# The last expert of a mixture-of-experts trunk: down products by column halves, a final norm in pieces, another order in the router

**Profiler page.** One profiled execution on the slowest core, in us unless ns is written; L12 is line 12 of the kernel. 1 busy time (PEld: TensorE's weight loads), 2 busy tenths in 40 slices (PEclk: granted clock), 3 DMA queues, 4 the chain that ended last, 5 costly groups with the idle time before them and its releaser, 6 DMA issues.

```text
span 1409.4 us, 19049 instructions
## 1 busy us (share of the span) xinstructions
PE 1378.2 (98%) x6434; PEld 1137.1 (81%) x6434; DVE 1122.4 (80%) x1069; ACT 908.2 (64%) x867; POOL 178.9 (13%) x302
## 2 busy tenths in 40 slices
PE   8999999999989999999999999999999999999995
PEld 6878888878778888888888888888888888888883
DVE  6786555556788889888988988898898889889885
ACT  5755444447476767776676777677677766767772
POOL 1311000003211111111111111111111111111110
PEclk9999999999999999999999999999999999999997
DMA  9357556533559999999999999899899989989992
GB/s 303 111 165 269 179 180 206 200 119 110 166 175 359 373 334 365 362 371 337 352 369 336 370 359 368 325 364 374 328 371 363 368 327 357 378 325 373 359 336 75
DMA packets 199582, 417.83 MB, mean 296 GB/s; under 512 B 13132, under 2 KB 39860, under 8 KB 199540
## 3 DMA queue, kind: packets, MB, share of 16 engines
q1 hardware_dynamic: 163844, 287.99, 58.3%
q0 software_dynamic: 35504, 129.25, 24.1%
q10 hardware_dynamic: 192, 0.05, 0.0%
HBM read 416.21 MB, written 1.05 MB: 296 GB/s over the span
## 4 chain that ended last, share of the span: by engine, by line
PE 94%; DVE 2%; issue 2%; POOL 1%; ACT 1%; POOLq 0%; DVEq 0%; ACTq 0%
PE pb L1750 43%; PE pb L1771 21%; PE pb L1389 21%; PE pb L1711 2%; PE pb L1758 2%; PE pb L1725 1%; PE pb L1481 1%; DVE s13l L930 1%; PE pb L1405 1%; POOL arena L531 1%; PE pb L1615 0%; DVE arena L1113 0%; PE pb L1525 0%; PE pb L1395 0%; PE pb L1513 0%
## 5 line engine op out<-in xcount | busy, mean ns | idle before, releaser
L930 DVE TENSOR_TENSOR s13l<-w,s13h 128x2048 fp32r<-128x2048 f32 x269 | 614.6, 2285 | 22.0 <-ACT s13h L602 15.6
L602 ACT ACTIVATE s13h<-w 128x2048 fp32r<-128x2048 f32 x269 | 513.1, 1913 | 37.0 <-DMA w<-in_moe_w 36.0
L1750 PE MATMUL pb<-s13h,hT_h 128*128 128x512 f32 x896 | 355.2, 396 | 0.1
L1750 PE MATMUL pb<-s13h,hT_l 128*128 128x512 f32 x896 | 349.4, 390 | 0.0
L1750 PE MATMUL pb<-s13l,hT_h 128*128 128x512 f32 x896 | 349.0, 389 | 0.0
L936 DVE TENSOR_TENSOR s2l<-w,s2h 128x1024 fp32r<-128x1024 f32 x246 | 299.9, 1219 | 14.2 <-PE pb L1389 12.6
L609 ACT ACTIVATE s2h<-w 128x1024 fp32r<-128x1024 f32 x246 | 257.1, 1051 | 6.3 <-DMA w<-in_moe_w 6.3
L551 POOL DMA_DIRECT2D w<-in_moe_w x224 | 118.4, 529 | 901.6 <-DVE s2l L936 888.7
L1750 PEld LDWEIGHTS pb<-s13h,hT_l 128*128 128x128 f32 x896 | 168.1, 188 | 36.3
L1750 PEld LDWEIGHTS pb<-s13h,hT_h 128*128 128x128 f32 x896 | 168.4, 188 | 34.4 <-DVE s13l L930 0.7
L1750 PEld LDWEIGHTS pb<-s13l,hT_h 128*128 128x128 f32 x896 | 168.5, 188 | 33.5
(11 more groups left out here) (246 smaller groups left out, 1124.3 us busy)
## 6 DMA issues: line engine op xcount, KB each, us to landing
w<-in_moe_w SPq DMA_DIRECT2D x224, 1024.0 KB
w<-in_moe_w POOLq DMA_DIRECT2D x224, 512.0 KB, 6.6
w<-in_dense_w SPq DMA_DIRECT2D x40, 512.0 KB
w<-in_w_in SPq DMA_DIRECT2D x15, 1024.0 KB
w<-in_dense_w POOLq DMA_DIRECT2D x21, 512.0 KB, 5.6
w<-in_w_out SPq DMA_DIRECT2D x8, 1024.0 KB
w<-in_dense_w SPq DMA_DIRECT2D x4, 384.0 KB
x_sb<-in_x SPq DMA_DIRECT2D x2, 512.0 KB, 4.7
```

The source lines that it names most:

```text
L602: nc.scalar.activation(s13h[:, n % HI], w13_wide[n % R13], ACT.Copy).then_inc(w13_hi, 1)
L930: V.tensor_tensor(s13l[:, n % LO], w13_wide[n % R13], s13h[:, n % HI].bitcast(fp32), ALU.subtract).then_inc(w13_lo, 1)
L1750: ins = mm(pb[:, q // 2, :], y[:, x, :], v[:, k, :], start=x == 0 and i == 0, stop=x == KD - 1 and i == 2)
```

**Old kernel.**

- time of the runs, median: 1413.86 us
- the profiled execution: 1411.31 us, its span 1409.4 us
- busy in the span: TensorE, VectorE, ScalarE, GpSimd: 98%, 80%, 64%, 13%
- TensorE busy from 800 to 1300 us, granted clock: 500.00 of 500 us, 1.00
- TensorE busy from 1376 to 1409 us, granted clock: 16.73 of 33 us, 0.78
- granted clock from 390 to 400 us (router): 0.73
- an up item (12 matmuls), a down item (6 matmuls) in the chain: 2.72 us, 1.37 us
- DMA share and rate from 800 to 1300 us: 0.97, 356 GB/s

**Task.**

```python
def rmsnorm(x, g):
    xf = x.astype(jnp.float32)
    y = xf * lax.rsqrt(jnp.mean(xf * xf, axis=-1, keepdims=True) + EPS)
    return (y * g.astype(jnp.float32)).astype(x.dtype)

def swiglu(t, w1, w3, w2):
    return (jax.nn.silu(t @ w1.astype(t.dtype)) * (t @ w3.astype(t.dtype))) @ w2.astype(t.dtype)

def moe_ffn(h, w_router, w1, w3, w2):      # 8 experts, top 2, hidden 3584
    ...
    logits = (t @ w_router.astype(t.dtype)).astype(jnp.float32)
    top_v, top_i = lax.top_k(logits, TOP_K)
    gate = jax.nn.softmax(top_v, axis=-1)
    combine = jnp.sum(jax.nn.one_hot(top_i, N_EXPERTS, dtype=jnp.float32) * gate[..., None], axis=1)
    out = jnp.zeros_like(t)
    for e in range(N_EXPERTS):
        out = out + combine[:, e:e + 1].astype(t.dtype) * swiglu(t, w1[e], w3[e], w2[e])
    return out.reshape(B, S, D)

def reference(x, ...):
    for l in range(DEPTH):                 # l = 0: dense swiglu, l = 1: experts
        h = rmsnorm(x, mix_norm_g[l])
        x = x + hybrid_mixer(h, ...)
        h = rmsnorm(x, ffn_norm_g[l])
        ...
        x = x + moe_ffn(h, ...)
    return rmsnorm(x, final_norm_g)
```

**Patch.** SBUF tensors are allocated in another order, with 32 columns less in the shared arena. In the router, the first half of the logit product is issued before the transposes of the second half, and small unused matmuls (`warm`) are added. In the last expert, TensorE does the last three up items without a down item between them, then the held-back down items 20 to 23 with the last `turn` among them, and then the last four down items for the first half of the columns and after that for the second half. The low parts of down items 22, 24 and 25 go to up low-part buffers that are free by then, and the last block's transposed parts too, instead of to `eT_h` and `eT_l`. The scatter, the addition to x and the squares are done by halves of the columns; the final scaling is shared: GpSimd multiplies the first half by the gain, ScalarE by the root, VectorE does the second half.

```diff
@@ layout: order of the sb(...) calls, ARENA = 8896 -> 8864, new buffers
+        late_h = s13h[:, (W13_MOE + N13 - 4) % HI, 0, :].rearrange("p (b s) -> p b s", s=PASS)
+        late_l = s13l[:, (W13_MOE + N13 - 2) % LO, 0, :].rearrange("p (b s) -> p b s", s=PASS)
+        late2_l = s13l[:, (W13_MOE + N13 - 1) % LO].rearrange("p k f -> p (k f)").rearrange("p (m d) -> p m d", d=D)
+        late22_l = s13l[:, (W13_MOE + N13 - 2) % LO].rearrange("p k f -> p (k f)")[:, 512:512 + D]
+        ss4 = sb("ss4", [P, 2 * NT])
@@ SyncE
             for t in range(NT):
                 sp.wait_ge(fin_r, t + 1)
+                sp.wait_ge(fin_a, t + 1)
                 sp.dma_start(out[0, t * P:(t + 1) * P, :], x_sb[:, t, :]).then_inc(s_out, 16)
@@ GpSimd, after the experts
+            pool.wait_ge(s_fgb, 16)
+            for t in range(NT):
+                pool.wait_ge(x_fin, t + 1)
+                nc.gpsimd.tensor_tensor(xs[:, t, 0:512], x_sb[:, t, 0:512], fgb[:, 0:512], ALU.mult).then_inc(xf_r, 1)
@@ ScalarE, step(j, last)
+                if last:
+                    turned_high(j, NB - 1, to=late_h)
                 for c in range(LAG):
-                    if c == 1:
+                    if c == 1 and not last:
                         turned_high(j, NB - 1)
...
-                act.wait_ge(s2_used, j * N2 + done2(W2_MOE + N2 - 1))
                 for half in range(2):
+                    if last and half == 0:
+                        act.wait_ge(y0_ps, 1)
+                    else:
+                        act.wait_ge(s2_used, j * N2 + done2(W2_MOE + N2 - 1))
...
-            act.wait_ge(x_moe, last_step * NT + (NT + 1))
-            link(nc.scalar.activation(xs[:, 0, :], x_sb[:, 0, :], ACT.Square, accum_out=ss[:, 0:1]))
-            nc.scalar.activation(ss[:, 0:1], ss[:, 0:1], ACT.Copy).then_inc(sq_a, 1)
+            for n, (t, half, i) in enumerate(((0, 0, 0), (1, 0, 2), (0, 1, 1))):
+                act.wait_ge(x_fin, n + 1)
+                link(nc.scalar.activation(sq_last[:, 0:512], x_sb[:, t, half * 512:half * 512 + 512], ACT.Square,
+                                          accum_out=ss4[:, i:i + 1]))
+            nc.scalar.activation(ss4[:, 0:3], ss4[:, 0:3], ACT.Copy).then_inc(sq_a, 1)
+            act.wait_ge(rstd_r, 5)
+            for t in range(NT):
+                act.wait_ge(xf_r, t + 1)
+                nc.scalar.activation(x_sb[:, t, 0:512], xs[:, t, 0:512], ACT.Copy, scale=rstd[:, t:t + 1]
+                                     ).then_inc(fin_a, 1)
@@ VectorE
+            def late_low2(j, i):
+
+                m = W2_MOE + i
+                dve.wait_ge(w2_hi, j * N2 + (m + 1))
+                if i == N2 - 6:
+                    dve.wait_ge(s13_used, j * N13 + done13(W13_MOE + N13 - 2))
+                    to = late22_l
+                elif i in (N2 - 4, N2 - 3):
+                    dve.wait_ge(s13_used, j * N13 + done13(W13_MOE + N13 - 1))
+                    to = late2_l[:, i - (N2 - 4)]
+                else:
+                    dve.wait_ge(s2_used, j * N2 + done2(m - {N2 - 5: 3, N2 - 2: 5, N2 - 1: 4}[i]))
+                    to = s2l[:, (m - 1) % LO]
+                V.tensor_tensor(to, w2[m % R2][:], s2h[:, m % HI].bitcast(fp32), ALU.subtract).then_inc(w2_lo, 1)
...
-                    low2(j, W2_MOE + c - LAG + 1)
+                    if c < 26 or not last:
+                        low2(j, W2_MOE + c - LAG + 1)
+                    elif c == 27:
+                        late_low2(j, N2 - 6)
...
+                if last:
+                    product(j, NB - 1)
+                    late_low2(j, N2 - 5)
+                    turned_low(j, NB - 1, high=late_h, to=late_l)
+                    for i in range(N2 - 4, N2):
+                        late_low2(j, i)
...
-            for t in range(NT):
-                add_scattered(last_step + 1, t, bank=(2, 6)[t])
-
-            dve.wait_ge(x_moe, last_step * NT + 2 * NT)
-            squares(4)
-            variance(4)
+            for n, (half, t) in enumerate(((0, 0), (0, 1), (1, 0), (1, 1))):
+                c = slice(half * 512, half * 512 + 512)
+                dve.wait_ge(lsct_ps, n + 1)
+                V.scalar_tensor_tensor(out=x_sb[:, t, c], in0=pb[:, (2, 6)[t] + half, :],
+                                       scalar=comb[:, bass.ds(last_step + 1, 1), t], in1=x_sb[:, t, c],
+                                       op0=ALU.mult, op1=ALU.add).then_inc(x_fin, 1)
+
+            dve.wait_ge(x_fin, 4)
+            link(V.tensor_tensor_reduce(out=sq_last[:, 512:], in0=x_sb[:, 1, 512:], in1=x_sb[:, 1, 512:],
+                                        scale=1.0, scalar=0.0, op0=ALU.mult, op1=ALU.add,
+                                        accum_out=ss4[:, 3:4]))
+            dve.wait_ge(sq_a, 5)
+            halves = ss4[:].rearrange("p (t h) -> p t h", t=NT)
+            link(V.tensor_tensor(ss[:], halves[:, :, 0], halves[:, :, 1], ALU.add))
+            V.tensor_scalar(var[:], ss[:], 1.0 / D, EPS, ALU.mult, ALU.add).then_inc(var_r, 1)
             dve.wait_ge(rstd_r, 5)
             dve.wait_ge(s_fgb, 16)
             for t in range(NT):
-                V.scalar_tensor_tensor(out=x_sb[:, t, :], in0=x_sb[:, t, :], scalar=rstd[:, t:t + 1],
-                                       in1=fgb, op0=ALU.mult, op1=ALU.mult).then_inc(fin_r, 1)
+                V.scalar_tensor_tensor(out=x_sb[:, t, 512:], in0=x_sb[:, t, 512:], scalar=rstd[:, t:t + 1],
+                                       in1=fgb[:, 512:], op0=ALU.mult, op1=ALU.mult).then_inc(fin_r, 1)
@@ TensorE, router
-            transpose_x(3, 1)
             pe.wait_ge(wrg_r, 1)
             for half in range(2):
+                if half:
+                    transpose_x(3, 1)
+                    warm(2, bank=2)
                 pe.wait_ge(xT_a, half + 1)
                 pe.wait_ge(xT_d, half + 1)
...
             ins.then_inc(lg_ps, 1)
-            warm(2)
+            warm(4, bank=2)
             pe.wait_ge(pick_r, 1)
...
             ins.then_inc(tot_ps, 1)
+            warm(2, bank=2)
@@ TensorE, last expert
+            def last_down(j):
+
+                pe.wait_ge(egT_r, j * NB + NB)
+                for half in range(2):
+                    c = slice(half * 512, half * 512 + 512)
+                    for q in range(4):
+                        m = N2 - 4 + q
+                        if half == 0:
+                            pe.wait_ge(w2_lo, j * N2 + (W2_MOE + m + 1))
+                        h = s2h[:, (W2_MOE + m) % HI, c]
+                        l = late2_l[:, q, c] if q < 2 else s2l[:, (W2_MOE + m - 1) % LO, c]
+                        for i, (g, w) in enumerate(((late_h, h), (late_h, l), (late_l, h))):
+                            ins = mm(pb[:, 4 + half, :], g[:, q, :], w, start=False, stop=q == 3 and i == 2)
+                        if half:
+                            ins.then_inc(s2_used, 1)
+                    if half == 0:
+                        ins.then_inc(y0_ps, 1)
+
+            def last_scatter(j):
+
+                for half in range(2):
+                    if half:
+                        pe.wait_ge(yl_r, j + 1)
+                    else:
+                        pe.wait_ge(yl0_r, 1)
+                        pe.wait_ge(ohT_r, j + 1)
+                    for t in range(NT):
+                        for i, y in enumerate((y_h, y_l)):
+                            ins = mm(pb[:, (2, 6)[t] + half, :], onehotT[:, t, :], y[:, 4 * half:4 * half + 4],
+                                     start=i == 0, stop=i == 1)
+                        ins.then_inc(lsct_ps, 1)
...
-                    down(j, c - LAG)
+                    if c < N13 - 3 or not last:
+                        down(j, c - LAG)
...
+                if last:
+                    down(j, N2 - 8)
+                    turn(j, NB - 1)
+                    down(j, N2 - 7)
+                    down(j, N2 - 6, low=late22_l)
+                    down(j, N2 - 5, low=s2l[:, (W2_MOE + N2 - 6) % LO])
+                    last_down(j)
+                    return
...
-            scatter(last_step + 1, 0)
-            scatter(last_step + 1, 1, bank=6)
+            last_scatter(last_step + 1)
```

More of the change, by code:

```diff
@@ L85, in sem @@
             return ctx.enter_context(nc.semaphore(name))
+        GI, CT = 32, 32
+        wif = sb("wif", [P, 3 * H, 2 * H])
+        prm = sb("prm", [P, P])
+        prmT = sb("prmT", [P, NROWS])
+        wr = sb("wr", [P, KD, E])
+        gate_sum = sb("gate_sum", [P, GI + H])
+        logit_sum = sb("logit_sum", [P, E])
+        neg_half = sb("neg_half", [P, NT * H])
+        expert_no = sb("expert_no", [P, NT, E])
+        top_i = sb("top_i", [P, NT, 8], u32)
         w13 = [sb(f"w13_{i}", [P, KH, 2, UF]) for i in range(R13)]
@@ L103, in trunk @@
         hT_l = sb("hT_l", [P, KD, SEQ], fp32r)
+        gT_h = sb("gT_h", [P, 2, SEQ], fp32r)
+        gT_l = sb("gT_l", [P, 2, SEQ], fp32r)
+        onehotT = sb("onehotT", [P, NT, P], fp32r)
+        ident = sb("ident", [P, P])
```

(70 more changed lines are left out.)

**After the run.** Run time stayed within half a per cent, down by 0.46%.

| | before | after |
|---|---|---|
| time, median (range, runs) | 1410.91 us (1409.1 to 1414.2, 6) | 1404.76 us (1402.88 to 1407.55, 6) |
| the profiled execution, its span | 1411.31, 1409.4 us | 1404.06, 1402.3 us |
| from the gather of one expert to that of the next | 123.79 us | 123.30 us |

The ratio is 0.9954 with a 95% interval of 0.9939 to 0.9969: 0.46% faster, 6.2 us between the medians (three more runs of the kernel before lie in its median here). The spans of the two profiles differ by 7.1 us.

The account below looks back on a forecast made before the run. The prediction took TensorE, busy without a gap at the full clock through the experts, as the bound, leaving wins only at router and end. Sum: 1413.86 - 2.5 (end) - 0.5 (router) = 1410.9 us, range 1406.5 to 1415.0.

Parts of the forecast that it names:

- the new layout: The new order of the SBUF tensors; claimed to do nothing, with no term in the sum.
- The start of the sum: The time of the kernel before, from which the predicted wins were subtracted: 1413.86 us.
- The end: Last expert, scatter and norm; claimed the last store is issued about 2.5 us earlier, entered as 2.5 us won.
- the last addition to x: In the scatter, first column half handled under the second; claimed at 1396.4 instead of 1397.8 us.
- the squares: In the final norm, done by halves of the columns; claimed to save some 0.6 us.
- the scaling: Last step of the norm; claimed 1.4 us shared by two engines instead of 2.48 on VectorE alone.
- The gaps of TensorE: Last expert; claimed idling of 0.85 and 0.6 us at up items 26 and 27, about 1.1 at the last down load.
- The down products: Last expert; claimed to end at about 1392.2 us, 0.8 us later than before.
- The last store: End of the kernel; claimed to be issued about 2.5 us earlier.
- The router: Ahead of the experts; claimed that only about 0.5 us arrives, as ScalarE is busy until 400.43 us.
- The gather: In the router, 6.52 us at a low clock; claimed added matmuls may save up to 3 us there.
- a slow last load and a falling clock: Last expert: loads some 2.6 us longer, half speed costs about 4.6, ending near 1418.6 us; slower by over 0.3%: 0.09.

**Why the prediction was wrong.**

**The main cause.** The kernel is 0.46% faster because the new order of the tensors puts the tiles gT_h and gT_l, the stationary operand of every down matmul, at the same offset modulo 512 bytes as the weight parts that stream against them and as the tokens. With the new order alone the kernel took 1404.56 us against 1409.8 (ratio 0.9954, 0.9939 to 0.9969), as the whole change does (0.9954); moving only these two tiles in the old order, to the offset of the weight parts, took 1404.59 against 1410.28. The changed kernel with the two tiles 64 bytes further on took 1419.87 us.

**The step that failed.** The prediction said that the new layout should do nothing. I gave it no term and no rival, since TensorE was busy without a gap and I took the duration of a matmul as fixed by its shape. It is not: 393 ns and 389 ns were the means of the same matmul before and after, and 400 ns with the tiles elsewhere. In back-to-back work that is 0.49 us of each expert (123.79 to 123.30), 3.9 us over the experts, and 0.6 us over the dense stage's down items: 4.5 us.

The Trainium skill, "SBUF — State Buffer", section "Operand start alignment", has a float32 operand start at a multiple of its element size, 4 bytes, and calls this a matter of legality, not speed. All offsets used here are such multiples, and they lie 1.1% of the whole time apart (1404.6 to 1420.2 us).

**The start of the sum was off too.** The sum began at 1413.86 us, the median of three runs. With three more runs the same kernel has 1410.91 us, and on two later occasions 17 runs each gave 1409.8 and 1410.28 us. Set 2.95 us lower, the range of 1406.5 to 1415.0 us would have reached down to 1403.55 and held the measured 1404.76; without the 4.5 us of the placement the measured time would have lain in the range as it stood. It took both to miss it. As a ratio, a gain of 0.2% was forecast and 0.46% measured.

**The rest of the gain.** About 3.0 us of the difference of the two profiles is the clock at the end of the dense stage: 0.52 from 285 to 292 us before, 1.00 after, with the same idle time ahead. The three profiles with the tiles at the matching offset have no low clock there, and the six with another offset all have 3.4 to 6.8 us of it. These are one profile each, so the link to the placement is argued, not shown; over all timed runs the mean granted clock was 0.992 to 0.993 with the matching offset and 0.989 to 0.991 without. What the placement does beside the clock can be told apart: of the runs whose mean granted clock was 0.992, the five with the tiles as before average 1409.6 us and the four with them at the matching offset 1404.9 us. These 4.7 us are near the 4.5 us that the matmul durations account for.

**The end: mechanism right, size too large.** I predicted that the new order of the last expert and the norm in pieces would win 2.5 us. The parts I named add up to 3.1 us (1.4 at the last addition to x, 0.6 at the squares, 1.1 at the scaling), so that sum did not close either. From the last expert's last but one turn (the transposes of a block of hidden columns) to the end, the three profiles with the new end have 39.4 to 39.5 us and the six with the old one 39.8 to 40.2: some 0.5 us, and 0.8 us between the kernels before and after. The gaps of TensorE came near to what was computed (0.86 and 0.32 us where 0.85 and 0.6 were forecast, 1.29 for 1.1). Mis-sized were these:

- The down products end 1.4 us later after that turn, not 0.8.
- The last addition to x ends 1.0 us sooner, not 1.4, and 0.3 us of that is clock: in the kernel before it fell at 1394.7 us, in the middle of the scatter.
- The squares by halves won nothing instead of 0.6 us, since VectorE's sum over 512 columns took 1.20 us beside GpSimd's multiplication and the one over 1024 columns had taken 1.23.
- The scaling won its 1.1 us. The last store was so issued 1.9 us sooner by that clock, but 1.1 us of this went again between its issue and the end (6.8 us before, 7.8 after). Why is open; the two stores are now issued 0.6 us apart instead of 1.2.

The Trainium skill, "SBUF — State Buffer", section "Who interferes with whom", has it that a VectorE instruction with two SBUF inputs contends with a GpSimd instruction that reads SBUF. The trace fits that: the sum of squares reads x twice and began at 1390.62 while GpSimd's multiplication ran until 1391.26. By an estimate from these rows, 0.64 us of standing still and half of the 1.23 us for 1024 columns make 1.25 us, where 1.20 was measured. No run here separates the two engines.

**The router: nothing, where 0.5 us was forecast.** I had the gather gain up to 3 us and 0.5 us of it arrive. The gather won 2.7 us (6.52 to 3.81), but the up items wait for ScalarE, as forecast, and the first of them started 6.2 us behind the start of the gather, where it had been 6.3. What I had left out is that their first matmuls then ran at the low clock, so that a lead of 3.5 us was 2.35 us at the third up item. With the router's edits alone the kernel took 1411.15 us, ratio 1.0006 (0.9994 to 1.0018).

**Rival.** The way to slower that I named, a slow last load and a falling clock, did not happen: the load took 3.7 us from issue to use, and the clock stayed at 1.00 through the second half and the scatter.

**What to carry to other kernels.**

Where TensorE runs back to back, compare the mean duration of equal matmuls between two traces before looking for waits: 4 ns in 390 were most of this result. In this kernel it paid to give all tiles that feed the matmuls the same offset modulo 512 bytes; try that, and time it, in another. When a new tensor or a shorter scratch area moves the tensors behind it, expect an effect on stages that the edit does not name. An experiment that undoes part of a change must keep every tile's offset, or it measures the placement: the new end of this kernel, put into the kernel before with the tiles 128 bytes off, looked 10 us slower while its own part was 0.5 us faster. And take more than three runs for the time that a forecast starts from: here they stood 3 us too high, half of the effect.

**What was not expected of the hardware.**

- The spacing of fp32r matmuls of 512 columns depends on where the stationary tile lies relative to the other operands. With the distance of the two tiles gT from the weight parts taken modulo 512 bytes, an expert took 123.3 to 123.4 us at distance 0, 123.8 at 192, 124.6 at 128 and at 384, and 124.9 to 125.0 at 64 bytes; a down item of six matmuls took 1.36, 1.37 to 1.38, 1.40 and 1.40 us. The weight load instructions themselves stay at 188 ns. The mechanism is open. So is whether the partner is the streaming tile or the neighbouring stationary tile, as both always shared one offset here, and whether the period is 512 or 256 bytes.
- It spreads to neighbours: at distance 64 the up matmuls next to the down items were slower too, and the median up item took 2.75 us instead of 2.72, though their own tiles had not moved.
- Added matmuls in the router did not remove the low clock. It fell on the gather before (6.52 us), and after on the first up matmuls (0.77 us for the first of them).
